# Outputs of the RWKV-7 mixer formed with channels on partitions, and their norm sums taken by products with ones

## The chip, the core and the metric

The kernel runs on one core of a Trainium2 chip. The metric is the time of one execution on the device in microseconds. Three runs of the kernel before gave 1123.6, 1124.29 and 1124.68 us (median 1124.29). The profile is one more execution.

TensorE (PE in the profile) multiplies a stationary operand of up to 128x128 values (the weights, loaded by a separate instruction, PEld) with a moving operand, and writes to PSUM. VectorE is DVE, ScalarE is ACT, GpSimd is POOL, SyncE is SP.

## The reference

One step of a decoder with two layers. Each layer takes 288 tokens (256 of a prompt, and 8 sequences of 4 new tokens), normalises them, and multiplies by one large input projection, whose columns feed three mixers and three gates. The second mixer (RWKV-7 time mixing, 8 heads of 64 channels) is what the change touches:

```python
def step(S, inp):
    rt, wt, kt, vt, at, bt = inp
    sa = jnp.einsum('bhvk,bhk->bhv', S, at)
    S = S * jnp.exp(wt)[:, :, None, :] + sa[..., None] * bt[:, :, None, :] + vt[..., None] * kt[:, :, None, :]
    return S, jnp.einsum('bhvk,bhk->bhv', S, rt)
...
mu = jnp.mean(y_b, axis=-1, keepdims=True)
var = jnp.mean(jnp.square(y_b - mu), axis=-1, keepdims=True)
y_b = ((y_b - mu) * lax.rsqrt(var + GN_EPS)).reshape(B, L, W_BRANCH) * lp['gn_g_b'] + lp['gn_b_b']
bonus = jnp.sum(r_h * k_h * lp['rk_b'], axis=-1, keepdims=True) * v_h
o_b = (y_b + bonus.reshape(B, L, W_BRANCH)).astype(dt) * jax.nn.silu(z_b)
```

The output `o_b` goes through a branch projection, is gated, summed with the other two mixers' outputs, projected again and added to the residual. All values are 32-bit floats.

## The kernel before, in words

All 288 tokens are kept with channels on the 128 partitions and tokens along the free dimension. Nearly every product of the projections is therefore 128 weights by 128 rows with 288 tokens moving (`project`, L1297). One product in the code appears as two matmul instructions, each with its own weight load, where both operands are full 32-bit values; a turn (a transposition by TensorE, L1225) is one.

The order of work is one list, written out by `schedule`. The steps of the three mixers form a chain (`mixer_steps`), and the products of the large projections are spread between them as fillers: `FILL[i]` says how many filler steps (mostly one product of 288 tokens each) stand ahead of step number i of the chain. Every engine walks the same list and does its own part of each step, in that order, so an engine that waits in one step holds back its later steps. Waits are on counts of semaphores; the table `SIGNALS` says which step raises which one. The weights come through a ring of four buffers, filled by SyncE. The products of the projections go to three PSUM banks of their own; the mixers use five others, `M[0]` to `M[4]`.

The second mixer works by chunks: for each layer, for each group `g` of four heads (two pairs), the prompt is two tiles `t` = 0 and 1 of 128 tokens, and `t` = 2 is the 32 new tokens, handled by steps of their own up to `b_norm1`. Within a tile the corrections of the recurrence come from a triangular solve (`tri`, `lev_y`, `lev`), then from `b_w`, `b_u` and `b_y`. This order stands around the changed steps, for each `g`:

```
b_u(0)  b_norm3(2)  b_norm4(2)  b_y(0)  b_norm5(2)  b_norm1(0)  b_w(1)
b_norm6(2)  b_norm2(0)  b_u(1)  bs_out(0)  b_norm3(0)  b_norm4(0)
b_y(1)  b_norm1(1)  b_norm5(0)  b_norm6(0)  b_fin  b_norm2(1)
bs_out(1)  b_norm3(1)  b_norm4(1)  b_norm5(1)  b_norm6(1)
```

What the steps do in the kernel before, for t = 0 and 1:

- `b_y`, TensorE: the outputs of a tile into `M[2]`, tokens on partitions, 64 channels per head. For each of four heads one product of 64 columns with the values `BVN` moving (L1811) and one with the corrections `BU` moving (L1820); for t = 1 two more with the state `BST` moving (L1808). The state's own products go to `M[3]` (L1814, L1823). VectorE then copies `M[2]` to `BY` (L3216) and updates the state.
- `b_norm1`, VectorE: a sum over each head's 64 channels, the mean, and its subtraction (L3242 to L3244). `b_norm2`, ScalarE: squares into `BQ`. `b_norm3`, VectorE: sum of the squares (L3250). `b_norm4`, ScalarE: two functions on four sums per token (inverse root). `b_norm5`, VectorE: product with the inverse roots (L3260), and TensorE: two turns into `M[4]`, so that channels lie on partitions (L1225). `b_norm6`, VectorE: gain and shift out of PSUM (L3275), plus the bonus (L3277), times the gate (L3278), which completes `b_done`.
- `b_w` (L1783, L1785) and `b_u` (L1795), TensorE: the right-hand side of the corrections and the corrections themselves, the latter into `M[1]`, from where ScalarE copies them (0.38 us in the rows below, L2036 being the helper of every ScalarE function).
- `bs_out` (L1769): state of the new tokens, after a product of VectorE (L3162, signal `b_bex`). `b_fin`: two turns of the tile's last state. `b_norm5(2)`: a turn for the new tokens, after VectorE's L3258.

Lines after 2000 in these rows belong to ScalarE (below 2450) and VectorE.

## Time and profile before

| what | value |
|---|---|
| median of three runs | 1124.29 us |
| the profiled execution | 1122.23 us |
| its span, first to last instruction | 1120.4 us |
| mean granted TensorE clock | 0.998 of full speed |
| TensorE matmuls, busy | 1097.7 us (98%) |
| TensorE weight loads, busy | 886.8 us (79%) |
| VectorE, busy | 696.3 us (62%) |
| ScalarE, busy | 353.1 us (32%) |

The span is 1.8 us shorter than the time of its own execution, and that execution is 2.1 us below the median. Busy time of TensorE joins matmuls that overlap: each row has a length (0.27 us for a single one of 64 columns) which is longer than the distance to the next, as they are pipelined. What a run of matmuls takes is therefore read from start to start. In a timeline each row begins with the start in us from the beginning of the span, then the time from the start of the first of the run to the end of its last, the engine, the line, the operation with the shapes of weights and moving operand, and the count of instructions in the run.

### The profile page before, as it was taken

The numbers are of one execution on the slowest core, as the hardware profiler recorded it, in microseconds if no ns is written. First come the engines' busy times: TensorE is split into PE (matmuls) and PEld (weight loads), VectorE is DVE, ScalarE is ACT, GpSimd is POOL, SyncE is SP. The second block draws the span as 40 slices with busy tenths as digits, with TensorE's granted clock in tenths as the row PEclk, the third lists the DMA queues.
The fourth block names the chain that finished last, engine by engine and source line by source line (L and its number), as shares of the span: only waits on it lengthen the run. The fifth ranks groups of instructions, "written<-read, shape, count | busy, mean of one in ns | idle before, by whom it ended". The sixth has DMA issues, their size and how long they took to land.

```text
span 1120.4 us, 23102 instructions
## 1 busy us (share of the span) xinstructions
PE 1097.7 (98%) x8920; PEld 886.8 (79%) x8920; DVE 696.3 (62%) x1577; ACT 353.1 (32%) x809; POOL 133.5 (12%) x223
## 2 busy tenths in 40 slices
PE   7999999999999999999999999999899999999998
PEld 5778787767777798889977778777677778888997
DVE  4675647666766646467556674667667665463856
ACT  1242222422333264310323332233223432534013
POOL 0211402020130000000001123120202111000000
PEclk9999999999999999999999999999999999999999
DMA  8733136521432775453356321545124338544431
GB/s 266 226 113 119 33 111 201 129 79 39 86 118 77 210 267 151 151 170 127 103 159 180 113 87 54 183 145 126 40 83 109 87 97 281 185 142 161 141 114 43
DMA packets 162456, 148.57 MB, mean 133 GB/s; under 512 B 41641, under 2 KB 144655, under 8 KB 162157
## 3 DMA queue, kind: packets, MB, share of 16 engines
q1 hardware_dynamic: 156692, 135.40, 40.2%
q0 software_dynamic: 3104, 8.39, 2.3%
q10 hardware_dynamic: 2552, 3.32, 0.9%
q8 instruction: 72, 1.18, 0.4%
q14 instruction: 36, 0.29, 0.1%
HBM read 135.42 MB, written 11.07 MB: 131 GB/s over the span
## 4 chain that ended last, share of the span: by engine, by line
PE 92%; DVE 3%; ACT 1%; issue 1%; DMA 1%; SPq 1%; DVEq 0%; ACTq 0%
PE psum L1297 48%; PE psum L1338 10%; PE psum L1359 7%; PE psum L1225 5%; PE psum L1549 2%; PE psum L1566 2%; PE psum L1413 1%; PE psum L1424 1%; PE psum L1685 1%; PE psum L1951 1%; PE psum L1900 1%; DMA arena<-in_cache_k 1%; PE psum L1769 1%; PE psum L1930 1%; PE psum L1576 1%
## 5 line engine op out<-in xcount | busy, mean ns | idle before, releaser
L1297 PE MATMUL psum<-x_b,ring 128*128 128x288 f32 x928 | 242.8, 411 | 0.0
L1297 PE MATMUL psum<-x_a,ring 128*128 128x288 f32 x928 | 242.8, 411 | 0.0
L1297 PEld LDWEIGHTS psum<-x_b,ring 128*128 128x128 f32 x928 | 170.1, 190 | 48.5 <-issue 6.2
L1297 PEld LDWEIGHTS psum<-x_a,ring 128*128 128x128 f32 x928 | 170.1, 190 | 48.5 <-issue 6.2
L2036 ACT ACTIVATE arena<-psum 128x512 f32<-128x512 f32 (+7 forms) x181 | 78.2, 452 | 172.2 <-PE psum L1225 62.2
L1297 PE MATMUL psum<-z,ring 128*128 128x288 f32 (+1 forms) x384 | 83.5, 368 | 0.0
L1297 PEld LDWEIGHTS psum<-z,ring 128*128 128x128 f32 x384 | 62.3, 190 | 12.8 <-issue 2.3
L2036 ACT ACTIVATE arena<-arena 128x256 f32<-128x256 f32 (+9 forms) x102 | 44.5, 464 | 62.5 <-DVE arena L3300 28.3
L1225 PE MATMUL psum<-consts,arena 128*128 128x128 f32 (+2 forms) x362 | 53.6, 279 | 7.4 <-DMA arena<-in_x_prompt 4.9
L1225 PEld LDWEIGHTS psum<-consts,arena 128*128 128x128 f32 (+2 forms) x362 | 42.6, 144 | 17.7 <-issue 6.3
L2036 ACT ACTIVATE triangles<-psum 128x512 f32<-128x512 f32 (+2 forms) x48 | 24.7, 515 | 76.0 <-PE psum L1549 57.0
L3431 POOL TENSOR_TENSOR triangles<-triangles,consts 128x256 f32<-128x256 f32 x30 | 22.3, 743 | 199.1 <-DVE triangles L2958 146.2
L2036 ACT ACTIVATE conv_in<-psum 128x288 f32<-128x288 f32 (+2 forms) x60 | 18.4, 339 | 81.5 <-PE psum L1297 57.9
L3421 POOL TENSOR_TENSOR arena<-conv_in,params 128x128 f32<-128x128 f32 x24 | 10.5, 439 | 267.7 <-DVE conv_in L2776 219.4
L2036 ACT ACTIVATE psum<-psum 128x144 f32<-128x144 f32 x28 | 7.7, 275 | 88.3 <-PE psum L1338 85.4
L2803 DVE SCALAR_TENSOR_TENSOR arena<-conv_in,params,arena 128x256 f32<-128x256 f32 x72 | 32.5, 512 | 0.6
L2036 ACT ACTIVATE shift_in<-psum 128x256 f32<-128x256 f32 (+1 forms) x52 | 12.3, 289 | 60.6 <-PE psum L1297 60.4
L2036 ACT ACTIVATE shift_in<-psum,params_half 128x144 f32<-128x144 f32 (+1 forms) x44 | 17.7, 403 | 38.3 <-PE psum L1297 28.9
L2968 DVE TENSOR_TENSOR triangles<-triangles,psum 128x512 f32<-128x512 f32 x30 | 20.6, 688 | 14.7 <-PE psum L1566 13.9
L1359 PE MATMUL psum<-triangles,ring 128*128 128x144 f32 x192 | 29.1, 289 | 0.0
L1359 PEld LDWEIGHTS psum<-triangles,ring 128*128 128x128 f32 x192 | 25.4, 190 | 4.0 <-issue 4.0
L1549 PEld LDWEIGHTS psum<-triangles 64*64 64x64 f32 x480 | 16.7, 134 | 14.3 <-issue 13.5
(479 smaller groups left out, 1987.3 us busy)
## 6 DMA issues: line engine op xcount, KB each, us to landing
ring<-in_w_in SPq DMA_DIRECT2D x72, 1024.0 KB, 5.4
ring<-in_w_branch SPq DMA_DIRECT2D x12, 1024.0 KB, 5.5
arena<-in_cache_k SPq DMA_DIRECT2D x32, 256.0 KB, 3.1
arena<-in_cache_v SPq DMA_DIRECT2D x32, 256.0 KB, 3.6
ring<-in_w_out SPq DMA_DIRECT2D x8, 1024.0 KB, 5.2
ring<-in_w_pg SPq DMA_DIRECT2D x8, 1024.0 KB, 5.2
arena<-in_state_dn SPq DMA_DIRECT2D x8, 512.0 KB, 6.8
out_dn_sample<-arena POOLq DMA_DIRECT2D x8, 512.0 KB, 6.6
```

The costliest lines, as they stand in the source:

```text
L1225: return pe.transpose(out, in_, ident[0:w, 0:w])
L1297: ins = mm(out[:, 0:n], lhs, rhs(k), start=k == 0, stop=k == k_tiles - 1)
L1338: ins = mm(PS[:, b, 0:HALF], lhs, rhs, start=i in (1, 5) and j == 0, stop=j == 3, skip_group_check=True)
L1359: ins = mm(PS[:, b, 0:HALF], lhs, rhs, start=i in (1, 5) and j == 0, stop=j == 3, skip_group_check=True)
L1413: ins = mm(M[j][:, HALF * i:HALF * i + HALF], ring[:, c % RING, a:a + 128], Z[:, 2, k, HALF:NTOK], start=k == 0, stop=k == 3, skip_group_c ...
L1424: ins = mm(ple_bank(m)[:, 0:NTOK], WPL[:, k, 128 * m:128 * m + 128], PLT[:, k, :], start=k == 0, stop=k == 1)
L1549: ins = mm(y[other(r, t)], LM[r, h, :], INV[t][r, h, :], start=True, stop=True)
L1566: ins = mm(z[r], turned_inv, YL[t][o, h, :], start=True, stop=True)
L2036: return act.activation(out, in_, func, **kw)
L2803: ins = stt(UC[:, m, 0:SEQ], U[:, m, j:j + SEQ], conv_w(j, m), UC[:, m, 0:SEQ], MUL, ADD)
L2968: tt(INV2, INV2, level_banks, SUB).then_inc(S.sem("tri_iup"), 1)
L3431: return tt(LM, LT, bc(C(f"level{k}"), 1, [128, 4, 64]), MUL)
```

## The change

For t = 0 and 1, `b_y` now forms the outputs with channels on partitions. The stationary operand is the one that moved before: the values (or corrections, or the state) of a head pair, 128 channels; the moving operand is the matrices of both heads of the pair, 256 columns. Of the result, which fills a PSUM bank with 2 pairs x 2 heads x 128 tokens, the block of a head's own 64 channels is used, and the other half of each product is not. The moving state operand for t = 1 is the same 128 columns shown twice. VectorE copies the used blocks with two instructions, one for each half of the partitions.

As channels lie on partitions, the sums over a head are taken by TensorE: `b_norm1` multiplies `BY` with `ones_head` (ones in two blocks of 64x64) into `M[1]`, and VectorE subtracts a 64th of it; `b_norm3` does the same with the squares. `b_norm4` (ScalarE) then works on 256 columns out of PSUM instead of four. `b_norm5` has no turn any more; VectorE multiplies with gain and inverse root in two instructions, and `b_norm6` adds shift and bonus in two instructions and multiplies with the gate in one. The new tokens (t = 2) are handled as before.

New waits: `b_norm1` on TensorE waits for the corrections' copy, the last inverse roots and the copied outputs; `b_norm3` for the squares; `b_u` of tile 1 for the subtraction; `b_nat` and `c_rope` for the inverse roots. Gone are those of the removed turn. `FILL` moves two fillers from ahead of `b_norm3(g=0, t=1)` to ahead of `b_nat(1, 0)`, and five from ahead of `b_norm5(g=1, t=0)` to ahead of `b_norm1(g=1, t=1)`.

```diff
@@ -233,15 +233,15 @@
-    "out_sums": {"a_norm3": (1, None), "b_norm3": (1, None)},
-    "out_t": {"a_norm5": (1, None), "b_norm5": (1, None)},
+    "out_sums": {"a_norm3": (1, None), "b_norm3": (1, lambda st: st[3] == 2)},
+    "out_t": {"a_norm5": (1, None), "b_norm5": (1, lambda st: st[3] == 2)},
-                "a_spread": (1, None), "b_spread": (1, None), "c_rope": (1, None)},
+                "a_spread": (1, None), "b_spread": (1, None), "c_rope": (1, None), "b_norm1": (1, lambda st: st[3] < 2), "b_norm3": (1, lambda st: st[3] < 2)},

...
@@ -583,9 +583,9 @@
-        0, 1, 0, 0, 2, 0, 0, 0, 5, 0, 0, 0, 0, 2, 3, 0, 0, 0, 0, 5, 4, 0, 4, 0, 1, 0, 7, 1, 1, 0, 0, 0, 6, 1, 2, 0, 5,
+        0, 1, 0, 0, 2, 0, 0, 0, 5, 0, 0, 0, 0, 2, 3, 0, 0, 0, 0, 5, 4, 0, 4, 0, 1, 0, 5, 1, 1, 0, 2, 0, 6, 1, 2, 0, 5,
-        7, 0, 0, 1, 0, 0, 0, 0, 9, 0, 13, 1, 2, 1, 0, 6, 5, 0, 11, 0, 16, 14, 0, 0, 6, 1, 0, 8, 6, 1, 10, 2, 4, 2, 5,
+        7, 0, 0, 1, 0, 0, 0, 5, 4, 0, 13, 1, 2, 1, 0, 6, 5, 0, 11, 0, 16, 14, 0, 0, 6, 1, 0, 8, 6, 1, 10, 2, 4, 2, 5,

...
@@ -1696,6 +1696,7 @@
                 pe.wait_ge(S.sem("corrected_s"), S.count("corrected_s"))
                 pe.wait_ge(S.sem("b_snew"), S.count("b_snew"))
                 pe.wait_ge(S.sem("b_bonus_done"), S.count("b_bonus_done"))
+                pe.wait_ge(S.sem("out_roots"), S.count("out_roots"))
                 for pr in range(2):
                     ins = tr(M[1][:, 128 * pr:128 * pr + 128], FM[:, 8 + 2 * g + pr, tok(t)])
                 ins.then_inc(S.sem("nat_t"), 1)
...
@@ -1789,6 +1790,8 @@
             def b_u(l, g, t):
                 pe.wait_ge(S.sem("b_ws"), S.count("b_ws"))
                 pe.wait_ge(S.sem("tri_up"), S.count("tri_up"))
+                if t == 1:
+                    pe.wait_ge(S.sem("b_yc"), S.count("b_yc"))
                 TT = triangles(1 + g, t)[4]
                 for hd in range(4):
                     pr, hh = hd // 2, hd % 2
...
@@ -1800,25 +1803,20 @@
                 if t == 0:
                     pe.wait_ge(S.sem("b_ys"), S.count("b_ys", pos[("bs_y", l, g)]))
                 BN_, BVN_, BRB_ = of_tile(t, BN, BN1), of_tile(t, BVN, BVN1), of_tile(t, BRB, BRB1)
-                for hd in range(4):
-                    pr, hh = hd // 2, hd % 2
-                    cols = slice(64 * hh, 64 * hh + 64)
-                    out = M[2][:, 64 * hd:64 * hd + 64]
-                    if t == 1 and hh == 0:
-                        mm(M[2][:, 128 * pr:128 * pr + 128], vx(BAR1, 2, w)[:, pr, 1, :], BST[:, pr, :], start=pr == 0, stop=False,
+                y = M[2].rearrange("p (q h n) -> p q h n", q=2, h=2)
+                for pr in range(2):
+                    if t == 1:
+                        mm(y[:, pr], BST[:, pr, :], bc(vx(BAR1, 2, w)[:, pr, 1, :], 1, [128, 2, 128]), start=pr == 0, stop=False,
                            skip_group_check=True)
-
-                    mm(out, vx(of_tile(t, BKK, BKK1), 4, w)[:, hd, 1, :], BVN_[:, pr, cols], start=t != 1 and hd == 0, stop=False,
-                       skip_group_check=True)
+                    mm(y[:, pr], BVN_[:, pr, :], vx(of_tile(t, BKK, BKK1), 4, w)[:, 2 * pr:2 * pr + 2, 1, :], start=t == 0 and pr == 0,
+                       stop=False, skip_group_check=True)
                 for pr in range(2):
                     mm(M[3][:, 128 * pr:128 * pr + 128], BN_[:, pr, 1, :], BVN_[:, pr, :], start=pr == 0, stop=False,
                        skip_group_check=True)
 
                 pe.wait_ge(S.sem("corrected_s"), S.count("corrected_s"))
-                for hd in range(4):
-                    pr, hh = hd // 2, hd % 2
-                    ins = mm(M[2][:, 64 * hd:64 * hd + 64], BRB_[:, hd, :], BU[:, pr, 64 * hh:64 * hh + 64],
-                             start=False, stop=True, skip_group_check=True)
+                for pr in range(2):
+                    ins = mm(y[:, pr], BU[:, pr, :], BRB_[:, 2 * pr:2 * pr + 2, :], start=False, stop=True, skip_group_check=True)
                 for pr in range(2):
                     ins = mm(M[3][:, 128 * pr:128 * pr + 128], BN_[:, pr, 0, :], BU[:, pr, :], start=False,
                              stop=True, skip_group_check=True)
...
@@ -1832,19 +1830,27 @@
                     ins = tr(M[4][:, 128 * pr:128 * pr + 128], BST[:, pr, :])
                 ins.then_inc(S.sem("b_fin_t"), 1)
 
+            def b_norm1(l, g, t):
+                if t == 2:
+                    return
+                pe.wait_ge(S.sem("corrected_s"), S.count("corrected_s"))
+                pe.wait_ge(S.sem("out_roots"), S.count("out_roots"))
+                pe.wait_ge(S.sem("b_ys"), S.count("b_ys"))
+                mm(M[1][:, 0:256], C("ones_head"), of_tile(t, BY, BY1)[:, :, :], start=True, stop=True).then_inc(S.sem("square_sums"), 1)
+
+            def b_norm3(l, g, t):
+                if t == 2:
+                    return
+                pe.wait_ge(S.sem("corrected_s"), S.count("corrected_s"))
+                pe.wait_ge(S.sem("out_squares"), S.count("out_squares"))
+                mm(M[1][:, 0:256], C("ones_head"), BQ[:, :, :], start=True, stop=True).then_inc(S.sem("square_sums"), 1)
+
             def b_norm5(l, g, t):
+                if t < 2:
+                    return
                 pe.wait_ge(S.sem("out_normed"), S.count("out_normed"))
-                if t == 2:
-                    pe.wait_ge(S.sem("tri_up"), S.count("tri_up"))
-                    ins = tr(M[0][:, 0:128], BYB)
-                else:
-                    pe.wait_ge(S.sem("b_nats"), S.count("b_nats"))
-                    pe.wait_ge(S.sem("b_ws"), S.count("b_ws"))
-                    pe.wait_ge(S.sem("b_fin_s"), S.count("b_fin_s"))
-                    for pr in range(2):
-                        ins = tr(M[4][:, 128 * pr:128 * pr + 128], of_tile(t, BY, BY1)[:, pr, :])
-                ins.then_inc(S.sem("out_t"), 1)
-
+                pe.wait_ge(S.sem("tri_up"), S.count("tri_up"))
+                tr(M[0][:, 0:128], BYB).then_inc(S.sem("out_t"), 1)
 
             def c_rms(l, i):
                 pe.wait_ge(S.sem("squares"), S.count("squares", pos[("c_sq", l, i)]))
...
@@ -1855,6 +1861,7 @@
 
             def c_rope(l, i):
                 pe.wait_ge(S.sem("b_snew"), S.count("b_snew"))
+                pe.wait_ge(S.sem("out_roots"), S.count("out_roots"))
                 pe.wait_ge(S.sem("inv_roots"), S.count("inv_roots", pos[("c_rms", l, i)]))
                 pe.wait_ge(S.sem("c_rope"), S.count("c_rope", S.at - 1))
                 spread4(SQ[:, i, 0, :], C("spread_head"), 32)
...
@@ -2416,10 +2423,14 @@
 
             def b_norm4(l, g, t):
                 logs()
-                act.wait_ge(S.sem("out_sums"), S.count("out_sums"))
-                inv_root(b_sums(t, 1), b_sums(t, 1), 1.0 / 64, "c_gneps").then_inc(S.sem("out_roots"), 1)
+                if t == 2:
+                    act.wait_ge(S.sem("out_sums"), S.count("out_sums"))
+                    dst = src = b_sums(2, 1)
+                else:
+                    act.wait_ge(S.sem("square_sums"), S.count("square_sums"))
+                    dst, src = BQ[:, :, :], M[1][:, 0:256].rearrange("p (a n) -> p a n", a=2)
+                inv_root(dst, src, 1.0 / 64, "c_gneps").then_inc(S.sem("out_roots"), 1)
                 act.wait_ge(S.sem("out_roots"), S.count("out_roots"))
-
 
             def c_sq(l, i):
                 logs()
...
@@ -3212,8 +3223,10 @@
                 w = wid(t)
                 BY_ = of_tile(t, BY, BY1)
                 dve.wait_ge(S.sem("b_y"), S.count("b_y"))
-                dve.wait_ge(S.sem("out_t"), S.count("out_t"))
-                cp(flat(BY_[0:w]), M[2][0:w, 0:256]).then_inc(S.sem("b_ys"), 1)
+                for hh in range(2):
+                    r = rows_of(hh)
+                    ins = cp(BY_[r], M[2][r].rearrange("p (q h n) -> p q h n", q=2, h=2)[:, :, hh, :])
+                ins.then_inc(S.sem("b_ys"), 1)
                 dve.wait_ge(S.sem("b_ys"), S.count("b_ys"))
                 dve.wait_ge(S.sem("b_bm"), S.count("b_bm"))
                 new = M[3][:, 0:256].rearrange("p (a b) -> p a b", a=2)
...
@@ -3231,51 +3244,56 @@
                 ins.then_inc(S.sem("b_state"), 1)
                 dve.wait_ge(S.sem("b_state"), S.count("b_state"))
 
-            def heads_y(t):
-
+            def b_norm1(l, g, t):
                 if t == 2:
-                    return BSY[:, 0:64].unsqueeze(1), BSY[:, 64:128].unsqueeze(1), 1
-                return flat(of_tile(t, BY, BY1)).rearrange("p (h n) -> p h n", h=4), flat(BQ).rearrange("p (h n) -> p h n", h=4), 4
-
-            def b_norm1(l, g, t):
-                y, _, k = heads_y(t)
-                link(dve.tensor_reduce(b_sums(t, 0), y, AXX, ADD))
-                link(ts(b_sums(t, 0), b_sums(t, 0), 1.0 / 64, None, MUL))
-                tt(y, y, bc(b_sums(t, 0), 2, [128, k, 64]), SUB).then_inc(S.sem("b_yc"), 1)
+                    y = BSY[:, 0:64]
+                    link(dve.tensor_reduce(b_sums(2, 0), y, AXX, ADD))
+                    link(ts(b_sums(2, 0), b_sums(2, 0), 1.0 / 64, None, MUL))
+                    ts(y, y, b_sums(2, 0), None, SUB).then_inc(S.sem("b_yc"), 1)
+                else:
+                    dve.wait_ge(S.sem("square_sums"), S.count("square_sums"))
+                    y = flat(of_tile(t, BY, BY1))
+                    stt(y, M[1][:, 0:256], -1.0 / 64, y, MUL, ADD).then_inc(S.sem("b_yc"), 1)
                 dve.wait_ge(S.sem("b_yc"), S.count("b_yc"))
 
             def b_norm3(l, g, t):
-                _, sq, _ = heads_y(t)
+                if t < 2:
+                    return
                 dve.wait_ge(S.sem("out_squares"), S.count("out_squares"))
-                dve.tensor_reduce(b_sums(t, 1), sq, AXX, ADD).then_inc(S.sem("out_sums"), 1)
+                dve.tensor_reduce(b_sums(2, 1), BSY[:, 64:128], AXX, ADD).then_inc(S.sem("out_sums"), 1)
                 dve.wait_ge(S.sem("out_sums"), S.count("out_sums"))
 
             def b_norm5(l, g, t):
-                y, _, k = heads_y(t)
                 dve.wait_ge(S.sem("out_roots"), S.count("out_roots"))
                 if t == 2:
                     for hh in range(2):
                         ins = ts(BYB[:, 64 * hh:64 * hh + 64], BSY[:, 0:64], b_sums(2, 1), C("head_is")[:, hh:hh + 1], MUL, MUL)
                 else:
-                    ins = tt(y, y, bc(BSM[:, 1, :], 2, [128, 4, 64]), MUL)
+                    y = of_tile(t, BY, BY1)
+                    for pr in range(2):
+                        ins = stt(y[:, pr, :], y[:, pr, :], P("gn_g_b", 2 * g + pr), BQ[:, pr, :], MUL, MUL)
                 ins.then_inc(S.sem("out_normed"), 1)
                 dve.wait_ge(S.sem("out_normed"), S.count("out_normed"))
 
             def b_norm6(l, g, t):
                 w = wid(t)
-                dve.wait_ge(S.sem("out_t"), S.count("out_t"))
                 q = slice(2 * g, 2 * g + 2)
-                for pr in range(2):
-                    gain, shift = P("gn_g_b", 2 * g + pr), P("gn_b_b", 2 * g + pr)
-                    if t == 2:
+                if t == 2:
+                    dve.wait_ge(S.sem("out_t"), S.count("out_t"))
+                    y = BQ[:, :, 0:w]
+                    for pr in range(2):
+                        gain, shift = P("gn_g_b", 2 * g + pr), P("gn_b_b", 2 * g + pr)
                         for hh in range(2):
                             r, c = rows_of(hh), 64 * half_of(hh, pr) + 32 * (1 - pr)
                             ins = ts(BQ[r, pr, 0:32], M[0][r, c:c + 32], gain[r], shift[r], MUL, ADD)
-                    else:
-                        ins = ts(BQ[:, pr, :], M[4][:, 128 * pr:128 * pr + 128], gain, shift, MUL, ADD)
-                link(ins)
-                link(tt(BQ[:, :, 0:w], BQ[:, :, 0:w], BON[:, q, tok(t)], ADD))
-                stt(Z[:, 1, q, tok(t)], BQ[:, :, 0:w], 0.5, Z[:, 1, q, tok(t)], MUL, MUL).then_inc(S.sem("b_done"), 1)
+                    link(ins)
+                    link(tt(y, y, BON[:, q, tok(t)], ADD))
+                else:
+                    y = of_tile(t, BY, BY1)[:, :, :]
+                    for pr in range(2):
+                        ins = stt(y[:, pr, :], y[:, pr, :], P("gn_b_b", 2 * g + pr), BON[:, 2 * g + pr, tok(t)], ADD, ADD)
+                    link(ins)
+                stt(Z[:, 1, q, tok(t)], y, 0.5, Z[:, 1, q, tok(t)], MUL, MUL).then_inc(S.sem("b_done"), 1)
                 dve.wait_ge(S.sem("b_done"), S.count("b_done"))
 
 
```

## Rows read from the trace of the kernel before

**Rows 1.** The page: span, and busy time of each engine (share of the span).
```profile
span 1120.4 us, 23102 instructions
PE 1097.7 (98%) x8920; PEld 886.8 (79%) x8920; DVE 696.3 (62%) x1577; ACT 353.1 (32%) x809; POOL 133.5 (12%) x223
```

**Rows 2.** Waits of TensorE (us in total, times, longest): first and last of 12.
```profile
PE psum L1225 <- DMA arena<-in_x_prompt: 4.9, 1, 4.9
...
PE psum L1769 <- DVE arena L3162: 0.5, 2, 0.2
```

**Rows 3.** Timeline of TensorE (start, length, line, operation, count), tile 0, head group 0.
```profile
262.24 1.06 PE L1811 MATMUL psum<-arena 128*128 128x64 f32 x8
263.13 0.66 PE L1814 MATMUL psum<-arena 128*128 128x128 f32 x4
263.63 1.00 PE L1820 MATMUL psum<-arena 128*128 128x64 f32 x8
264.47 0.66 PE L1823 MATMUL psum<-arena 128*128 128x128 f32 x4
264.97 2.59 PE L1297 MATMUL psum<-x_b,ring 128*128 128x288 f32 x10
267.40 0.31 PE L1225 MATMUL psum<-consts,sampled 128*128 128x128 f32 x1
```

**Rows 4.** Timeline of TensorE, tile 1 of the same head group.
```profile
273.42 0.49 PE L1808 MATMUL psum<-arena 128*128 128x128 f32 x2
...
274.81 0.66 PE L1814 MATMUL psum<-arena 128*128 128x128 f32 x4
275.31 1.00 PE L1820 MATMUL psum<-arena 128*128 128x64 f32 x8
276.15 0.66 PE L1823 MATMUL psum<-arena 128*128 128x128 f32 x4
276.65 4.53 PE L1297 MATMUL psum<-x_b,ring 128*128 128x288 f32 x18
281.02 0.38 PE L1225 MATMUL psum<-consts,arena 128*128 128x128 f32 x2
281.24 2.11 PE L1297 MATMUL psum<-x_b,ring 128*128 128x288 f32 x8
283.31 0.41 PE L1225 MATMUL psum<-consts,arena 128*128 128x128 f32 x2
```

**Rows 5.** Timeline of TensorE: products with the constant ones, and what follows.
```profile
215.01 2.11 PE L1445 MATMUL psum<-tmp,consts 128*128 128x288 f32 x8
216.96 0.41 PE L1297 MATMUL psum<-x_b,ring 128*128 128x288 f32 x1
```

**Rows 6.** Timeline of VectorE, behind tile 0 and tile 1 of head group 0.
```profile
265.23 0.42 DVE L3216 COPY arena<-psum 128x256 f32<-128x256 f32 x1 [3.79 <-PE psum L1823]
...
266.79 0.54 DVE L3258 TENSOR_SCALAR sampled<-sampled,arena,consts 128x64 f32<-128x64 f32 x2
...
281.51 0.73 DVE L3275 TENSOR_SCALAR conv_in<-psum,params 128x128 f32<-128x128 f32 x2 [1.17 <-PE psum L1225]
...
282.74 0.43 DVE L3278 SCALAR_TENSOR_TENSOR z<-conv_in,z 128x256 f32<-128x256 f32 x1
```

**Rows 7.** Timeline of ScalarE: copy of the corrected values, tile 1.
```profile
272.05 0.38 ACT L2036 ACTIVATE arena<-psum 128x256 f32<-128x256 f32 x1
```

**Rows 8.** Timeline of TensorE and VectorE, head group 1, ahead of its tile 1.
```profile
344.83 0.70 PE L1297 MATMUL psum<-x_b,ring 128*128 128x288 f32 x2
345.04 0.69 DVE L3162 TENSOR_TENSOR arena<-arena,consts 128x512 f32<-128x512 f32 x1
...
345.78 1.08 PE L1769 MATMUL psum<-arena 64*64 64x512 f32 x4 [0.25 <-DVE arena L3162]
```

More of the change, by code:

```diff
@@ L1997, in _ @@
                       bs_nat=bs_nat, bs_pairs=bs_pairs, bs_sq=bs_sq, bs_inv=bs_inv, bs_s0=bs_s0, bs_w=bs_w, bs_u=bs_u, bs_y=bs_y, bs_out=bs_out,
-                      b_fin=b_fin, b_norm5=b_norm5, c_rms=c_rms, c_rope=c_rope, c_nat=c_nat, c_score=c_score,
+                      b_fin=b_fin, b_norm1=b_norm1, b_norm3=b_norm3, b_norm5=b_norm5, c_rms=c_rms, c_rope=c_rope, c_nat=c_nat, c_score=c_score,
                       c_prob=c_prob, c_pv=c_pv, c_out=c_out, c_keys=c_keys, c_past=c_past, c_sprob=c_sprob, c_spv=c_spv, c_sout=c_sout, y_out=y_out, y_end=y_end)
```

## The prediction

> **What bounds the kernel now.** First the page: TensorE's matmuls are busy for 98% of the span, VectorE for 62%, ScalarE for 32% [rows 1]. Busy time of pipelined matmuls can hide short gaps, so the waits of TensorE come next: the whole list is twelve rows, from 4.9 us (the first input from memory) down to 0.5 us, 17.6 us in sum, and none of its rows is a turn, a product or a filler of the steps that change [rows 2]. Then the timeline, where gaps hidden by pipelining can be seen. In the run of 18 filler products behind `b_y(1)` the instructions start 4.37/18 = 0.243 us apart, and the turn behind them starts just when the nineteenth would (276.65 + 18 x 0.243 = 281.02) [rows 4]. The run of ten behind `b_y(0)` ends as tightly: 264.97 + 2.43 = 267.40, where the turn starts [rows 3]. So TensorE is the bound around this change, and time added to it there reaches the end, unless a wait behind it shrinks.
>
> **Price of a matmul instruction by its columns.** With 128x128 weights, from start to start: 64 columns 0.89/8 = 0.111 us (L1811) and 0.84/8 = 0.105 us (L1820); 128 columns 0.50/4 = 0.125 us (L1814) [rows 3]; 288 columns 0.243 us [rows 4], and with the constant ones as weights 1.95/8 = 0.244 us [rows 5]. At 64 columns the price hardly follows the columns, at 288 it is 0.84 ns per column. No row has 256 columns on full weights. The bounds are 0.125 us (not cheaper than half the columns) and 0.244 us (not dearer than 288); by columns it is 0.216, on the line between 128 and 288 it is 0.219. I take 0.217 us, the row of 288 being the nearest.
>
> **TensorE, tile 0.** Removed: the four products with the values and the four with the corrections, each two instructions of 64 columns, 0.89 + 0.84 = 1.73 us; the two turns of `b_norm5`, 281.24 - 281.02 = 0.22 us [rows 3, 4]. Sum 1.95. Added: per pair one product with the values and one with the corrections, four products or 8 instructions of 256 columns, 8 x 0.217 = 1.74; the two products with ones, 4 instructions, 0.87. Sum 2.60. Net +0.65 us. The output products alone come out even: half as many instructions at twice the price, since half of what they compute is not used. The state's own products stay.
>
> **TensorE, tile 1.** Removed: L1808 and L1811 together, 274.81 - 273.42 = 1.39, L1820 0.84, the turns 0.22: 2.45 us [rows 4]. Added: six products, 12 instructions, and four for the sums: 16 x 0.217 = 3.47. Net +1.02 us; the state's product doubles its columns for the broadcast.
>
> Two layers by two groups make four of each tile: 4 x (0.65 + 1.02) = **+6.7 us**. At the bounds of the price the 4 x (12 + 16) = 112 new instructions cost 14.0 or 27.3 us against 17.6 removed: -3.6 or +9.7 us.
>
> **VectorE.** In `b_y` one copy of 0.42 becomes two on half the partitions each [rows 6]; the shape per partition stays 256 elements, so I count 0.42 each, and 0.42 us more ahead of everything behind. Taken away: two reductions and three passes of the norm and its bonus, all as wide as these, and the two products out of PSUM (0.73 us); added: one pass that reads PSUM and four of 128 elements, at most 0.37 each by the same row. Between 0.6 and 1 us less for a tile, 5 to 8 us in all, on an engine that is not the bound.
>
> **ScalarE.** `b_norm4` works on 256 columns instead of four, twice. One function of that width is 0.38 us [rows 7], so some 0.8 us. Behind `b_norm3(0, 1)` TensorE has two filler steps, then (the FILL change) two more before `b_nat`, which now waits for the roots: 8 x 0.243 = 1.9 us. That hides it. The roots of tile 0 are asked for only behind `b_y(1)` and five fillers. Costed at nothing; without that cover it would be 0.8 us each time.
>
> **Waits.** (a) The turn of the new tokens in `b_norm5(2)` follows VectorE's L3258, which ends at 267.33, 0.07 us ahead of the turn's start [rows 3, 6]. The second copy of `b_y(0)` stands before L3258, so the turn is about 0.4 us late. Queued behind it on TensorE are the new `b_norm1(0)` and `b_w(1)`, and VectorE waits for both. Four times 0.4: +1.7. (b) In group 1 that time comes back soon: two filler instructions from 344.83 end at 345.32, but `bs_out` starts only at 345.78, behind L3162 (345.04 + 0.69) [rows 8]. VectorE's part up to there waits for ScalarE's gate function more than for TensorE, so this gap of 0.46 is filled by the delayed work: twice 0.46, -0.9. (c) `b_fin` of group 0 waits for `b_done`: 281.24 + 8 x 0.243 = 283.18, turn at 283.31, just behind L3278 (ends 283.17) [rows 4, 6]. With the turn and its round trip gone, `b_done` is nearly 2 us earlier: twice 0.13, -0.3. (d) `b_norm1` on TensorE waits for `BY`. For tile 0 the copies are done before L3258, for tile 1 five filler steps (2.4 us) cover two copies (0.9 us). `b_u(1)` waits for the subtraction, but it waits already for a copy that stands behind it on VectorE. Both nothing. Sum of the waits +0.5 us.
>
> **The sum.** +6.7 + 0.5 = +7.2 us. The profiled execution took 1122.23 us (span 1120.4 and 1.8 around it), so 1129.4 for it; the median of the runs is 2.1 us above it, so **1131.5 us**, 0.64% more.
>
> **Rivals.**
>
> Faster: the instruction is what costs, not its columns, and the change has fewer of them. Removed are 18 instructions of tile 0 and 22 of tile 1, added 12 and 16: 48 fewer with their weight loads. At the 0.111 us of the short ones that is -5.3 us, with the waits -4.8: 1119.5 us. For it: weight loads are busy 79% of the span, and the 64-column rows cost what a load costs, not what 64 columns do. Against it: at 288 columns the price is 2.2 times that [rows 4, 5], with the same load in each. It decides if 256 columns cost under (17.6 - 0.5)/112 = 0.153 us.
>
> The Trainium skill (Perfetto Trace Analysis, Identifying the Most-Contended Engine) says that busy time of matmuls is no good measure of TensorE's headroom, and that the busy share of weight loads, beside the arithmetic done, is. By that rule the 98% overstates the bound, the 79% leaves a fifth free, and a change that spares weight loads should help. The starts in a run at 288 columns, 0.243 us apart with no wait in them, show no such room, so I keep this at a low chance.
>
> No change: TensorE's added work is real, but VectorE's lighter load shortens waits that pipelining hides, in the whole second mixer. All 5 us of it given back would leave about +2: 1126.3 us. For it: `bs_out`, `b_fin` and `b_norm5(2)` do wait for VectorE. Against it: those gaps are 0.1 to 0.5 us each, and the runs between them are dense.
>
> Slower than forecast: the round trip TensorE, VectorE, TensorE at `b_norm1(0)` isn't absorbed. VectorE stands still for the turn (0.19), the product (0.43) and its end, some 0.9 us, while `b_w` and `b_u(1)` queue behind. Four times 0.9, and (b) and (c) don't come: 6.7 + 1.7 + 3.6 = +12.0, 1136.3 us. Against it: what VectorE does next, the copy of `b_w`, needs TensorE anyway, and two or more fillers stand before `b_u(1)`.
>
> That the change doesn't do what it says has no place here: the instructions are written out.
>
> **Chances.** The forecast 0.72, fewer instructions 0.08, no change 0.09, the round trip 0.11. Runs of this kernel differ by 0.1%, and about 0.2% (2.2 us) is what can be told from no change. Faster by more 0.09, within it 0.09, slower by more 0.82. Price of the new instruction from 0.20 to 0.235 us is -1.9 to +2.0, waits -1 to +2, and a part of the third and of the last rival: 1125 to 1135 us.
>
> **What would show it.** Right: runs of 256 columns 0.21 to 0.22 us apart; `M[2]`'s products 1.7 us for tile 0 and 2.6 for tile 1; a pair of instructions with ones 0.43 us; the same total of filler time; TensorE's waits no longer than now; VectorE busy 5 to 8 us less. Wrong: a pitch near 0.13 us (first rival); gaps behind `bs_out`, in `b_nat` or before the levels that are gone (second); VectorE's copy of `b_w` and `b_u(1)` late by a microsecond with TensorE idle (last). The prediction falls if TensorE turns out to have waited, unseen, for more than 7 us in these steps.

## The result: 0.5% slower, and the profile after

The changed kernel took 1130.86 us in the median of five runs (1130.11 to 1133.76), the kernel before 1124.29. The ratio is 1.0053, with a 95% interval of 1.0036 to 1.0069. Measured again later beside other kernels it was 1130.53 us, with a ratio of 1.0036 (1.0023 to 1.0048). The forecast was 1131.5 us.

The page of the changed kernel, the lines that answer to [rows 1]:

```profile
span 1130.3 us, 22986 instructions
PE 1106.8 (98%) x8872; PEld 892.5 (79%) x8872; DVE 689.0 (61%) x1561; ACT 356.4 (32%) x809; POOL 133.5 (12%) x223
```

TensorE is busy 9.1 us more with 48 matmul instructions fewer, VectorE 7.3 us less. Next its timeline, TensorE, tile 0 of head group 0 in the first layer, against [rows 3]. L1811 and L1819 are the output products now, L1839 is the first product with ones:

```profile
262.85 1.08 PE L1811 MATMUL psum<-arena 128*128 128x256 f32 x4
263.77 0.61 PE L1814 MATMUL psum<-arena 128*128 128x128 f32 x4
264.21 1.03 PE L1819 MATMUL psum<-arena 128*128 128x256 f32 x4
265.08 0.61 PE L1821 MATMUL psum<-arena 128*128 128x128 f32 x4
265.52 2.59 PE L1297 MATMUL psum<-x_b,ring 128*128 128x288 f32 x10
268.38 0.33 PE L1225 MATMUL psum<-consts,sampled 128*128 128x128 f32 x1 [0.26 <-DVE sampled L3270]
268.54 0.60 PE L1839 MATMUL psum<-arena,consts 128*128 128x256 f32 x2
268.98 0.38 PE L1784 MATMUL psum<-arena 128*128 128x128 f32 x2
```

The four instructions of L1819 take 265.08 - 264.21 = 0.87 us, 0.217 each, as the forecast took for 256 columns; those of L1811 take 0.92. All of `b_y(0)` takes 265.52 - 262.85 = 2.67 us, where it took 2.73: half the instructions at twice the price. The product with ones costs 0.44 us. The turn starts 0.43 us later than the ten fillers allow (265.52 + 2.43 = 267.95).

Tile 1 of the same group, against [rows 4]; L1846 is the product of the squares with ones, the one of tile 0:

```profile
273.73 1.08 PE L1770 MATMUL psum<-arena 64*64 64x512 f32 x4
274.74 0.70 PE L1846 MATMUL psum<-conv_in,consts 128*128 128x256 f32 x2
275.28 0.59 PE L1809 MATMUL psum<-arena 128*128 128x256 f32 x2
...
277.00 0.61 PE L1814 MATMUL psum<-arena 128*128 128x128 f32 x4
277.45 1.03 PE L1819 MATMUL psum<-arena 128*128 128x256 f32 x4
278.31 0.61 PE L1821 MATMUL psum<-arena 128*128 128x128 f32 x4
278.76 2.59 PE L1297 MATMUL psum<-x_b,ring 128*128 128x288 f32 x10
281.18 0.59 PE L1839 MATMUL psum<-arena,consts 128*128 128x256 f32 x2
```

`b_y(1)` takes 278.76 - 275.28 = 3.48 us where it took 3.23, and the products with ones 0.54 and 0.44 us. The fillers between are as dense as before, so all of this is paid.

How the time adds up along the trace, read as start in the changed kernel minus start in the kernel before, for steps that are in both:

| from, to (step) | before, us | difference at start, end | gained there |
|---|---|---|---|
| group 0, layer 0: `b_u(0)` to `b_pairs` of group 1 | 261.33, 293.54 | +0.61, +2.37 | +1.76 |
| group 1, layer 0: `b_u(0)` to `c_rms` | 333.41, 371.87 | +2.55, +4.14 | +1.59 |
| group 0, layer 1: `b_u(0)` to `b_pairs` of group 1 | 811.17, 843.38 | +5.86, +7.62 | +1.76 |
| group 1, layer 1: `b_u(0)` to `c_rms` | 883.34, 921.78 | +8.61, +10.22 | +1.61 |

The four places of the change hold +6.7 us, and +6.8 us in a second profile of the same kernel (e5). Of the products, the sums with ones less the turns are 1.4 us a group (0.44 + 0.54 + 0.44 + 0.43 - 2 x 0.22), and the outputs 0.2 us (-0.06 + 0.25): the new sums are most of the cost. The two profiled executions lie 9.8 us apart (1122.23 and 1132.05), more than the medians, and the other 3.1 us are in stretches that the change does not touch: +0.6 ahead of the first place, most of it at the start, where TensorE waits for the first inputs from memory; +0.2 between the first two; +1.7 between the second and the third, of which 0.7 around turns that wait for cached keys from memory and 1.0 in the levels of group 0 in layer 1, where the granted clock differs (last section); +1.0 between the last two, of which the cause is not known; and -0.4 behind the last. Such stretches differ from one execution to the next in both kernels, whose runs spread by 2 to 7 us.

### The profile page after: what moved, and what is told of

Read it like the earlier page. It is cut to its first block, busy times and chain, and to the rows that moved or that the text cites. A ratio compares the mean times of both kernels' runs of the same rounds, so it can differ in the third digit from the quotient of the medians.

```text
span 1130.3 us, 22986 instructions
## 1 busy us (share of the span) xinstructions
PE 1106.8 (98%) x8872; PEld 892.5 (79%) x8872; DVE 689.0 (61%) x1561; ACT 356.4 (32%) x809; POOL 133.5 (12%) x223
## 4 chain that ended last, share of the span: by engine, by line
PE 93%; DVE 3%; issue 1%; DMA 1%; ACT 1%; SPq 1%; DVEq 0%; ACTq 0%
PE psum L1297 47%; PE psum L1338 10%; PE psum L1359 7%; PE psum L1225 5%; PE psum L1549 2%; PE psum L1566 2%; PE psum L1413 1%; PE psum L1424 1%; PE psum L1685 1%; PE psum L1958 1%; PE psum L1907 1%; DMA arena<-in_cache_k 1%; PE psum L1770 1%; PE psum L1937 1%; PE psum L1786 1%
## 5 line engine op out<-in xcount | busy, mean ns | idle before, releaser
L1225 PE MATMUL psum<-consts,arena 128*128 128x128 f32 (+3 forms) x346 | 50.8, 281 | 8.2 <-DMA arena<-in_x_prompt 4.9
L1225 PEld LDWEIGHTS psum<-consts,arena 128*128 128x128 f32 (+3 forms) x346 | 40.9, 146 | 16.8 <-issue 5.7
L2043 ACT ACTIVATE z<-psum 128x288 f32<-128x288 f32 (+3 forms) x30 | 11.7, 397 | 52.6 <-PE psum L1297 50.3
```

The costliest lines, as they stand in the source:

```text
L1225: return pe.transpose(out, in_, ident[0:w, 0:w])
L2043: return act.activation(out, in_, func, **kw)
```

## The experiments

The theory: TensorE is the bound in these steps, an instruction of 256 columns costs by its columns, and so the change adds the products with ones and the unused halves. The rivals: the number of instructions with their weight loads sets the price; the added products lie in waits; the round trip between TensorE and VectorE costs more than the products.

The medians come from several chips. The kernel before took 1125.92 us beside e1, e2, e3 and e4, 1126.37 beside e5, e6 and e7, and 1123.0 beside e8. A difference of two medians, or a median beside a forecast in absolute time, can therefore be off by 1 to 2 us. What a profile holds in the four places of the table above repeats much better (6.73 and 6.76 us in the two profiles of the changed kernel, -0.71 twice in e7 and e8). All against the profile of the kernel before:

| run | ratio of the times | in the four places, us | against the changed kernel, us | forecast for that, us |
|---|---|---|---|---|
| changed kernel, and again (e5) | 1.0053, 1.0036 | +6.7, +6.8 | | |
| e1, half the columns | 0.9968 | -1.6 | -8.3 | -8.5 |
| e2, products with ones twice | 1.0118 | +13.6 | +6.9 | +6.9 |
| e4, the old filler list | 1.0085 | +10.4 | +3.7 | +2 to +3 |
| e6, one filler more | 1.0151 | +19.2 | +12.5 | -1.4 to -1.0 |
| e3, heads by halves | 1.0039 | +3.2 | -3.5 | -8.9 |
| e7 and e8, the same grouped | 0.9979, 0.9994 | -0.7, -0.7 | -7.4 | -2.6 against e3 (-3.9 came) |

**Half the columns.** The output products move one head's matrix instead of two; the other head's outputs are left out. The state's product and VectorE's copy change in the same way (not shown).

```diff
-    mm(y[:, pr], BVN_[:, pr, :], vx(of_tile(t, BKK, BKK1), 4, w)[:, 2 * pr:2 * pr + 2, 1, :], ...)
+    mm(y[:, pr, 0], BVN_[:, pr, :], vx(of_tile(t, BKK, BKK1), 4, w)[:, 2 * pr, 1, :], ...)
...
-    ins = mm(y[:, pr], BU[:, pr, :], BRB_[:, 2 * pr:2 * pr + 2, :], ...)
+    ins = mm(y[:, pr, 0], BU[:, pr, :], BRB_[:, 2 * pr, :], ...)
```

> The changed kernel with the output products of b_y moving 128 columns (the matrix of one head of the pair) in place of 256; the other head's outputs are left out. The number of matmul instructions and weight loads stays. Theory (columns set the price): 80 instructions (4 x (8 + 12)) fall from the measured 0.217 us to about 0.11 us each, -8.5 us against the changed kernel, so about 1122.4 us. Rival (the instruction and its weight load set the price): no difference, about 1131 us.

Measured: 1122.43 us (1120.68 to 1124.32), ratio to the kernel before 0.9968 (0.9955 to 0.9982); 8.4 us under the changed kernel, and 8.3 in the four places. Its TensorE timeline for tile 0:

```profile
262.51 0.66 PE L1811 MATMUL psum<-arena 128*128 128x128 f32 x4
263.01 0.61 PE L1814 MATMUL psum<-arena 128*128 128x128 f32 x4
263.45 0.61 PE L1819 MATMUL psum<-arena 128*128 128x128 f32 x4
263.90 0.61 PE L1821 MATMUL psum<-arena 128*128 128x128 f32 x4
264.35 2.59 PE L1297 MATMUL psum<-x_b,ring 128*128 128x288 f32 x10
```

With as many instructions and weight loads, L1819 falls from 0.87 to 0.45 us. The columns set the price above 128, and the rival by weight loads falls. What moves here is half of the columns, at the same count of instructions; whether a complete kernel can drop the unused halves for nothing is what e3 and e7 ask.

**Products with ones twice.**

```diff
-    mm(M[1][:, 0:256], C("ones_head"), BQ[:, :, :], start=True, stop=True).then_inc(S.sem("square_sums"), 1)
+    for _ in range(2):
+        ins = mm(M[1][:, 0:256], C("ones_head"), BQ[:, :, :], start=True, stop=True)
+    ins.then_inc(S.sem("square_sums"), 1)
```

(and the same in `b_norm1`)

> The changed kernel with each product with ones issued twice (the second overwrites the first with the same values). Theory (TensorE is the bound in these steps and every product with ones is paid in full): 8 tiles x 4 more instructions x 0.217 = +6.9 us against the changed kernel, about 1137.8 us. Rival (the products with ones lie in time in which TensorE waits anyway, for the VectorE round trip): +0 to +2 us. Rival (the round trip TensorE, VectorE, TensorE is not absorbed): more than +9 us.

Measured: 1139.11 us (1135.23 to 1139.89), ratio 1.0118 (1.0097 to 1.0138): +8.3 us against the changed kernel, with runs that spread by 4.7 us. Its TensorE timeline shows four instructions in 0.87 us where there were two in 0.44, and the next step directly behind:

```profile
268.55 1.04 PE L1840 MATMUL psum<-arena,consts 128*128 128x256 f32 x4
269.42 0.39 PE L1784 MATMUL psum<-arena 128*128 128x128 f32 x2
```

Every product with ones is paid in full; none hides in a wait. The four places hold 13.6 us, 6.9 more than in the changed kernel, which is the forecast; the other 1.4 us between the medians lie outside them.

**The old filler list.** The changed kernel with `FILL` of the kernel before.

> The changed kernel with the FILL list of the kernel before. Theory: in group 1 the product with ones of b_norm1(1, 1) stands right behind b_y(1) and waits for the two copies of VectorE (0.2 + 0.9 us) with TensorE idle, twice; in group 0 b_nat waits some 0.2 us for the roots, twice: +2 to +3 us against the changed kernel, about 1133.5 us. Rival (waits of this kind are absorbed behind): within 0.5 us of the changed kernel. In neither case does the FILL edit explain why the changed kernel is slower than the kernel before.

Measured: 1134.96 us (1134.56 to 1136.89), ratio 1.0085 (1.0067 to 1.0103): +4.1 us against the changed kernel. Its list of TensorE's waits has a row which the changed kernel's has not, and its timeline shows the place in group 1 of layer 0:

```profile
PE psum L1839 <- DVE arena L3228: 2.2, 2, 1.1
...
354.03 0.61 PE L1821 MATMUL psum<-arena 128*128 128x128 f32 x4
355.74 0.67 PE L1839 MATMUL psum<-arena,consts 128*128 128x256 f32 x2 [1.11 <-DVE arena L3228]
```

The four instructions of L1821 take 0.44 us, so TensorE could have begun the product with ones at 354.47 and began 1.27 us later, behind the two copies. That makes 2.5 us in two layers. In group 0 `b_nat` waits for the roots of ScalarE (0.3 us, twice, in the same list). The mechanism was expected; the four places hold 3.7 us more than in the changed kernel, 0.7 above the upper end. So the moved fillers were needed by the change and are not what made it slower.

**One filler more before the late turn.** `FILL[115]` and `FILL[178]` plus one, `FILL[120]` and `FILL[181]` minus one.

> The changed kernel with one filler step more ahead of b_norm5(2) in each group (FILL entries 115 and 178 plus one), taken from behind b_w(1) (entries 120 and 181 minus one). Theory: the turn of the new tokens is 0.43 us late in each group since VectorE copies twice before it; half a microsecond of filler covers it. In group 0 that is won (2 x 0.4 us), in group 1 it was given back mostly before bs_out and only some 0.1 to 0.3 us each is won: -1.0 to -1.4 us against the changed kernel. Rival (the delay only moves behind b_w(1), where the filler is now missing): no difference.

Measured: 1143.68 us (1142.93 to 1145.76), ratio 1.0151 (1.0131 to 1.0172): 13 us slower than the changed kernel, a miss of both. The timeline of ScalarE, VectorE and TensorE in group 1 of layer 0 shows why (this kernel's lines are numbered six lower):

```profile
342.62 1.28 ACT L2029 ACT_TABLE_LOAD   x1 [0.17 <-ACT z L2037]
343.92 0.68 ACT L2037 ACTIVATE tanh_z<-z 128x576 f32<-128x576 f32 x1
344.70 0.76 DVE L2593 SCALAR_TENSOR_TENSOR z<-tanh_z,z 128x576 f32<-128x576 f32 x1 [3.12 <-ACT tanh_z L2037]
345.50 0.54 DVE L3264 TENSOR_SCALAR sampled<-sampled,arena,consts 128x64 f32<-128x64 f32 x2
346.09 0.47 PE L1219 MATMUL psum<-consts,sampled 128*128 128x128 f32 x1 [4.14 <-DVE sampled L3264]
```

The sixth filler at that place is not a product but the gate step `z_silu`. As every engine walks one list, VectorE's part of it now stands ahead of L3264, waits for a table load and a function of ScalarE, and TensorE waits for L3264 for 4.14 us. The same happens in layer 1 (8.3 us for both in its list of waits). During each wait the granted clock fell to 1.2 GHz, see the last section, and the steps from the turn to `b_u(1)` took 7.2 us in layer 0 where the changed kernel took 4.9. In group 0, where the filler was a product, the turn starts without a wait, but now `b_u(1)` has one, as the filler ahead of it is missing:

```profile
270.42 0.70 PE L1291 MATMUL psum<-x_b,ring 128*128 128x288 f32 x2
271.17 1.10 PE L1792 MATMUL psum<-arena 128*128 128x64 f32 x8
```

The two fillers end at 270.42 + 0.49 = 270.91, and `b_u(1)` starts 0.26 us later, behind VectorE's copy of `b_w`. Only 0.15 us of the 0.43 are won. For group 0 the rival was nearer than the theory: the delay mostly moved behind `b_w(1)`. That says what a filler can hide there; it does not make the late turn cheaper in the changed kernel.

**Heads by halves of the array.** A complete kernel: each head's product has its own 64 channels as weights and writes its own half of the partitions, 128 columns moving, so nothing is computed that is not used. The state's product is 128 columns once, and VectorE copies once.

```diff
-    mm(y[:, pr], BVN_[:, pr, :], vx(of_tile(t, BKK, BKK1), 4, w)[:, 2 * pr:2 * pr + 2, 1, :], ...)
+    for hh in range(2):
+        r = rows_of(hh)
+        mm(y[r, pr], BVN_[:, pr, r], vx(of_tile(t, BKK, BKK1), 4, w)[:, 2 * pr + hh, 1, :], ...)
```

> Complete kernel: the outputs still have channels on partitions, but each head is a product of its own with 64 channels as weights, written to its own half of the partitions, 128 columns moving; the state product is 128 columns once; one copy of VectorE in place of two. Theory: two products on different halves of the array's columns run beside each other, a pair of instructions for about 0.125 us. M[2]'s products fall from 1.79 to 1.0 us (tile 0) and from 2.59 to 1.44 us (tile 1), 4 x 1.94 = -7.8 us, and the turn of the new tokens is no longer late (-1.1 us): about 1122 us, just under the kernel before. Rival (the two halves do not overlap, each instruction costs 0.11 us): the products stay at 1.8 and 2.2 us, about 1128 us.

Measured: 1129.92 us (1128.3 to 1134.46), ratio 1.0039 (1.0024 to 1.0054), far less than forecast. In the four places it is 3.5 us faster than the changed kernel, where 8.9 were forecast. TensorE's timeline for tile 0, and for tile 1 from `b_y(1)` on:

```profile
262.69 0.66 PE L1812 MATMUL psum<-arena 128*64 128x128 f32 x8
263.28 0.71 PE L1815 MATMUL psum<-arena 128*128 128x128 f32 x4
263.92 0.66 PE L1822 MATMUL psum<-arena 128*64 128x128 f32 x8
264.51 0.71 PE L1824 MATMUL psum<-arena 128*128 128x128 f32 x4
265.06 2.59 PE L1297 MATMUL psum<-x_b,ring 128*128 128x288 f32 x10
...
274.38 0.38 PE L1809 MATMUL psum<-arena 128*128 128x128 f32 x2
274.69 0.44 PE L1812 MATMUL psum<-arena 128*64 128x128 f32 x4
275.06 0.49 PE L1809 MATMUL psum<-arena 128*128 128x128 f32 x2
275.48 0.44 PE L1812 MATMUL psum<-arena 128*64 128x128 f32 x4
275.85 0.71 PE L1815 MATMUL psum<-arena 128*128 128x128 f32 x4
276.49 0.66 PE L1822 MATMUL psum<-arena 128*64 128x128 f32 x8
277.08 0.71 PE L1824 MATMUL psum<-arena 128*128 128x128 f32 x4
277.63 2.59 PE L1297 MATMUL psum<-x_b,ring 128*128 128x288 f32 x10
```

The halves do overlap, better than assumed: eight instructions in 0.59 us, 0.074 each, so that rival falls. But the products on the full array between them (L1815, L1824), which took 0.44 us each in the changed kernel, take 0.64 and 0.55. In tile 1 the order goes between full array and halves six times, and `b_y(1)` takes 277.63 - 274.38 = 3.25 us. `b_y` gained 0.53 us a group in place of 1.94. The turn of the new tokens starts right behind its fillers (265.06 + 2.43 = 267.49), as forecast for a single copy.

**The same products, grouped.** The order inside `b_y`: the state's part and `M[3]` with the values first, then all products by halves, then `M[3]` with the corrections.

> The kernel of e3_column_tiles with the order inside b_y changed: all products on the full array first (the state's part, M[3] with the values), then the eight products by halves of the columns together, then M[3] with the corrections. Theory (in e3 each change between products on the full array and on halves of it costs about 0.1 us: M[3]'s four instructions took 0.64 and 0.55 us there and 0.44 in the changed kernel): 0.15 us less for tile 0 and 0.5 us for tile 1, 4 x 0.65 = -2.6 us against e3. Rival (the dearer M[3] products come from something else, such as their place behind a wait): no difference to e3.

Measured: 1124.78 us (1122.52 to 1127.23), ratio 0.9979 (0.9966 to 0.9993). TensorE's timeline, tile 0 and then tile 1:

```profile
262.79 0.66 PE L1811 MATMUL psum<-arena 128*128 128x128 f32 x4
263.38 0.66 PE L1816 MATMUL psum<-arena 128*64 128x128 f32 x8
263.87 0.61 PE L1823 MATMUL psum<-arena 128*64 128x128 f32 x8
264.40 0.71 PE L1825 MATMUL psum<-arena 128*128 128x128 f32 x4
264.95 2.59 PE L1297 MATMUL psum<-x_b,ring 128*128 128x288 f32 x10
...
274.27 0.61 PE L1809 MATMUL psum<-arena 128*128 128x128 f32 x4
...
276.83 2.59 PE L1297 MATMUL psum<-x_b,ring 128*128 128x288 f32 x10
```

`b_y(0)` is 2.16 us (2.37 in the kernel of e3, 2.67 in the changed one, 2.73 before), `b_y(1)` 2.56 (3.25, 3.48, 3.23). Against e3 that is 0.9 us per group, 3.6 in all, more than the 2.6 forecast: only the order of the same products was changed, so the changes between full array and halves do cost time. Tile 1 has two of them left of six, and is 0.69 us shorter: 0.17 us for each, where 0.1 had been assumed.

**Is that faster than the kernel before?** The same kernel again:

> The kernel of e7_grouped_tiles once more, since its lead over the kernel before is small. If the lead is real, the ratio is again below 1 with its interval, about 0.998; if it was the spread of that chip's runs, the ratio is within 0.001 of 1, as the rows of TensorE suggest: per group b_y is 1.2 us shorter than in the kernel before, and the products with ones less the turns are 1.5 us longer, with about 0.3 us of waits gone.

Measured: 1122.55 us (1120.0 to 1124.86) beside 1123.0 for the kernel before, ratio 0.9994 (0.9983 to 1.0004). The lead of e7's median was not confirmed. The four places hold -0.7 us in both profiles, 0.06% of the time, which is within this run's interval and too little for these medians to show. The version is level with the kernel before, and it is some 6 to 7 us faster than the changed one. The rows say why: 0.57 + 0.67 us are gained in `b_y` for a group, against 1.4 us for two products with ones for each of two tiles, less the turns; the waits that are gone make up the rest.

**The changed kernel again**, as the baseline of e6 and e7:

> The changed kernel once more, beside the two kernels below on the same chip, as their baseline. Expected: a ratio to the kernel before of 1.0053 as measured, within 0.002; any theory says the same.

Measured: 1130.53 us (1129.31 to 1132.31), ratio 1.0036 (1.0023 to 1.0048).

## Why the prediction was right, point by point

- **TensorE is the bound here.** Shown by e2: 6.9 us of work added to it lengthen the four places by 6.9 us. The list of twelve waits sums to 18.2 us, not to the 17.6 given with [rows 2]; nothing else rests on that sum.
- **Price of 256 columns**, 0.217 us taken between 0.125 and 0.244: 0.217 measured. e1 shows that columns set it.
- **Tile 0, +0.65:** measured -0.06 (`b_y`) + 0.44 + 0.54 (products with ones) - 0.22 (turns) = +0.70. The second product with ones costs 0.10 more behind `bs_out`, whose products use quarters of the array; the kernel before paid the same on L1808, which stood there.
- **Tile 1, +1.02:** measured +0.25 + 0.44 + 0.43 - 0.22 = +0.90. Here a term was off: the forecast left `M[3]`'s products at 0.125 us an instruction, and they fell to 0.11, as the short products beside them are gone. The two tiles together are +1.60 us a group, 6.4 in all, where the forecast said 6.7.
- **Waits, +0.5.** (a) The turn is 0.43 us late, as worked out, and on time again in e3 and e7, which copy once. (b) 0.46 us were to be given back before `bs_out` in group 1. There the fillers (348.08 + 0.49 = 348.57) are followed by `bs_out` at 348.72, so 0.15 of the old gap is left and 0.3 was given back: this step was too large by a third. It took the whole gap for a wait for VectorE, but `bs_out` starts 0.15 us behind its fillers even when VectorE is done before them (L3173 ends at 348.33). (c) The wait of `b_fin` in group 0 is gone. (d) Nothing, as said; e4 shows that the FILL edit is what makes it nothing. By these rows the waits are +0.8 us (1.7 - 0.6 - 0.3), not +0.5, while the products came out 0.3 us below the forecast, so that two misses cancel. A gain that was not forecast is 0.08 us a group on the first product of `b_w`, which no longer stands right behind the turn (0.22 us where it took 0.30). The four places gained 6.7 us where the forecast said 7.2; the rows add up to 6.4 + 0.8 - 0.3 = 6.9, so 0.2 us are not accounted for.
- **ScalarE and VectorE.** VectorE 7.3 us less (5 to 8 forecast), ScalarE 3.3 us more, both hidden. The roots of a tile take 0.98 us, where 0.8 was counted.
- **The rivals.** Fewer instructions: refuted by e1. No change through relief of VectorE: VectorE was relieved, and TensorE waited for it no less (1.0 us for the late turn is new in its list, 0.5 at `bs_out` is gone). The round trip: VectorE does stand still before L3256 for 0.93 us, with no gap on TensorE behind it. The Trainium skill (Perfetto Trace Analysis, Identifying the Most-Contended Engine) has TensorE's headroom judged by the arithmetic done and the busy share of weight loads; what the prediction drew from that, a fifth left free that fewer loads would use, did not hold here: with 48 loads fewer the kernel is slower, and the share of weight loads is 79% in both.

The agreement of the median to 0.6 us is partly luck: single runs spread by more, and the errors in the waits and in the products have opposite signs.

## What to carry to other kernels

When TensorE is the bound, count its instructions by columns from start to start, not by number. Here the price was the same up to 128 columns (0.11 us) and doubled to 256 (0.217): putting two heads side by side as weights halved the instructions and computed two blocks of which one is thrown away, which gained nothing. Giving each head its own half of the array's columns computes only what is needed, and pays if such products stand together. A reduction moved from VectorE to TensorE must be paid on the engine that is full, and a filler list may be shifted only after a look at what kind of step the next filler is.

## What the runs showed of the hardware that was not expected

- An instruction of 128 columns costs no more than one of 64: 0.11 us in e1 (0.45/4) against 0.105 to 0.111 in [rows 3]. In the kernel before it cost 0.125 between runs of 64 columns.
- Two products on different halves of the array's columns overlap: 0.061 to 0.074 us an instruction. Within such a run of e7 the starts come in twos, 0.007 us apart, and the twos follow each other at 0.109 us, the price of one instruction on the full array. Each change between the full array and halves of it costs about 0.17 us (3.25 - 2.56 over four changes); part of it shows on the full-array side (0.64 and 0.55 us for four instructions that take 0.44 elsewhere).
- The granted clock fell inside some executions. A table of stretches (start and end, length, busy TensorE with its count, granted clock, share and rate of DMA) of the changed kernel, among the small products of the levels in layer 1, of the same kernel in e5, and of e6 around the wait of 4.14 us:

```profile
800.00:815.00 15.00, 13.23 (x245) 0.89 0.11 36
```
```profile
800.00:815.00 15.00, 12.94 (x260) 1.00 0.07 21
```
```profile
340.00:350.00 10.00, 5.86 (x25) 0.70 0.36 105
```

The 0.89 is a mean over a stretch at 2.4 GHz with a part at 1.2 GHz (805.4 to 808.8); the difference to the kernel before grew by 1.0 us there. TensorE had stood idle for 1.59 us up to 803.84. In e5 the same kernel stands idle for 1.59 us at the same step and keeps 2.4 GHz. The profiles of e1, e3 and e7 show a fall there, those of the kernel before, e2, e4 and e8 show none, so this is not put down to the change. In e6 the clock stood at 1.2 GHz from 344.1 to 350.9, that is from within the idle time of 4.14 us, and the products behind it (0.95 us for a run of four that takes 0.56) ran at the lower level; the same followed in layer 1, from 907.3 to 914.1.
